# Stick-breaking suffix sums: the summand in two halves, two heads in one product

## The diff under test

The masked softplus is split once more: ScalarE copies it into an fp32r tile (high half) and VectorE subtracts that to get the low half, in spare parts of `hh`, `hl`, `a_hi` and `a_lo` (`t_parts`). The triangle and the ones are copied to fp32r once. The suffix products then read fp32r operands, both heads of a group in one product: three products for the high half and three for the low one, added up in PSUM. Both heads' first 256 sums now lie in bank 6 and their last 128 in bank 7, so VectorE subtracts them in two instructions, and TensorE waits for both.

```diff
--- before.py
+++ after.py
@@ -57,7 +57,7 @@
 AT = {
     "diff": dict(scores=(5, 6, 9, 10, 17, 18, 21, 22), turn=(8, 9, 12, 13, 20, 21, 24, 25),
                  values=(11, 12, 13, 14, 23, 24, 25, 26), back=(13, 14, 15, 16, 25, 26, 27, 28)),
-    "stick": dict(scores=(5, 6, 9, 10, 17, 18, 21, 22), suffix=(8, 9, 12, 13, 20, 21, 24, 25),
+    "stick": dict(scores=(5, 6, 9, 10, 17, 18, 21, 22), parts=(7, 8, 11, 12, 19, 20, 23, 24), suffix=(8, 9, 12, 13, 20, 21, 24, 25),
                   values=(11, 12, 14, 15, 24, 25, 26, 27)),
     "slide": dict(scores=(5, 6, 8, 9, 10, 11, 12, 13), turn=(8, 9, 11, 12, 13, 14, 15, 16),
                   values=(9, 10, 12, 14, 14, 15, 16, 17)),
@@ -199,8 +199,8 @@
         w_hi = sb("w_hi", [P, RING, BE], F32R)
         w_lo = sb("w_lo", [P, RING, BE], F32R)
         x = sb("x", [P, KC, T])
-        a_hi = [sb(f"a_hi{i}", [P, KC, T], F32R) for i in range(2)]
-        a_lo = [sb(f"a_lo{i}", [P, KC, T], F32R) for i in range(2)]
+        a_hl = [sb(f"a_hl{i}", [P, 2, KC, T], F32R) for i in range(2)]
+        a_hi, a_lo = [t[:, 0, :, :] for t in a_hl], [t[:, 1, :, :] for t in a_hl]
         qT = sb("qT", [P, KC, T])
         kT = sb("kT", [P, KC, T])
         v = sb("v", [P, QB, D])
@@ -212,6 +212,8 @@
         ident = sb("ident", [P, P])
         ones = sb("ones", [P, P])
         upper = sb("upper", [P, P])
+        upper_r = sb("upper_r", [P, P], F32R)
+        ones_r = sb("ones_r", [P, P], F32R)
         r_all = sb("r_all", [P, 2, T])
         sd = sb("sd", [P, T])
         rT = sb("rT", [P, QB])
@@ -341,6 +343,9 @@
         t_ln = sem("t_ln")
         sp_sum = sem("sp_sum")
         sp_ready = sem("sp_ready")
+        s_exact = sem("s_exact")
+        t_hi_ready = sem("t_hi_ready")
+        t_lo_ready = sem("t_lo_ready")
         cs_done = sem("cs_done")
         z_less = sem("z_less")
         a_exp = sem("a_exp")
@@ -419,6 +424,14 @@
         def of_group(ap, g):
 
             return ap[:, 2 * (g % 4):2 * (g % 4) + 2, :]
+
+        def t_parts(g):
+
+            if g % 2 == 0:
+                return [t[:, 0:3, :].rearrange("p a b -> p (a b)").rearrange("p (s k) -> p s k", s=2) for t in (hh, hl)]
+            a, c = (1, KC - 3) if g < 7 else (0, 0)
+            return [t[:, c:c + 3, :].rearrange("p a b -> p (a b)").rearrange("p (s k) -> p s k", s=2)
+                    for t in (a_hi[a], a_lo[a])]
 
         def taken_of(ph, typ, j):
 
@@ -710,9 +723,17 @@
                 act.wait_ge(t_step, 2 * g + 2)
                 act.activation(t, t, ACT.Ln, bias=1.0).then_inc(t_ln, 1)
 
+            def t_hi(g):
+                act.wait_ge(sp_ready, g + 1)
+                if g >= 2:
+                    act.wait_ge(cs_done, g - 1)
+                if g == 7:
+                    act.wait_ge(blocks_done, ph["n"] + N)
+                act.activation(t_parts(g)[0], of_group(tbuf, g), ACT.Copy).then_inc(t_hi_ready, 1)
+
             def weights_of(g):
                 z = of_group(zbuf, g)
-                act.wait_ge(z_less, g + 1)
+                act.wait_ge(z_less, 2 * g + 2)
                 act.activation(z, z, ACT.Exp).then_inc(a_exp, 1)
 
             def stick_hi(g):
@@ -779,8 +800,14 @@
                 act.wait_ge(back_done, 8 * ph["diff"] + g + 1)
                 act.activation(a_hi[a][:, g, :], PS[:, back_bank(g), 0:T], ACT.Copy, scale=sub).then_inc(act_hi[a], 1)
 
+            if form == "stick":
+                act.wait_ge(s_const, 3)
+                act.activation(upper_r[:, :], upper[:, :], ACT.Copy).then_inc(s_exact, 1)
+                act.activation(ones_r[:, :], ones[:, :], ACT.Copy).then_inc(s_exact, 1)
             for h in range(2 * (N + 4)):
                 i, b = h // 2, ph["n"] + h // 2
+                if form == "stick" and h in at["parts"]:
+                    t_hi(at["parts"].index(h))
                 if form == "diff":
                     if h in at["turn"]:
                         copy_turned(at["turn"].index(h))
@@ -1246,14 +1273,17 @@
 
                 def suffix(g):
 
-                    pe.wait_ge(sp_ready, g + 1)
+                    pe.wait_ge(t_lo_ready, g + 1)
+                    if g == 0:
+                        pe.wait_ge(s_exact, 2)
                     if g >= 1:
-                        pe.wait_ge(z_less, g)
-                    for s in range(2):
-                        t, o = tbuf[:, 2 * (g % 4) + s, :], PS[:, 6 + s, :]
-                        pe.matmul(o[:, 0:T], upper[:, :], t[:, 0:T], start=True, stop=False, skip_group_check=True)
-                        pe.matmul(o[:, P:T], ones[:, :], t[:, T:3 * P], start=False, stop=True, skip_group_check=True)
-                        ins = pe.matmul(o[:, T:3 * P], upper[:, :], t[:, T:3 * P], start=False, stop=True,
+                        pe.wait_ge(z_less, 2 * g)
+                    near, far = PS[:, 6, :].rearrange("p (s t) -> p s t", s=2), PS[:, 7, 0:T].rearrange("p (s t) -> p s t", s=2)
+                    for e, t in enumerate(t_parts(g)):
+                        pe.matmul(near, upper_r[:, :], t[:, :, 0:T], start=e == 0, stop=False, skip_group_check=True)
+                        pe.matmul(near[:, :, P:T], ones_r[:, :], t[:, :, T:3 * P], start=False, stop=e == 1,
+                                  skip_group_check=True)
+                        ins = pe.matmul(far, upper_r[:, :], t[:, :, T:3 * P], start=e == 0, stop=e == 1,
                                         skip_group_check=True)
                     ins.then_inc(cs_done, 1)
 
@@ -1800,7 +1830,14 @@
                 def less_suffix(g):
                     z = of_group(zbuf, g)
                     dve.wait_ge(cs_done, g + 1)
-                    dve.tensor_tensor(z, z, PS[:, 6:8, 0:3 * P], ALU.subtract).then_inc(z_less, 1)
+                    near, far = pairs(PS[:, 6, :]), pairs(PS[:, 7, 0:T])
+                    dve.tensor_tensor(z[:, :, 0:T], z[:, :, 0:T], near, ALU.subtract).then_inc(z_less, 1)
+                    dve.tensor_tensor(z[:, :, T:3 * P], z[:, :, T:3 * P], far, ALU.subtract).then_inc(z_less, 1)
+
+                def t_lo(g):
+                    dve.wait_ge(t_hi_ready, g + 1)
+                    hi, lo = t_parts(g)
+                    dve.tensor_tensor(lo, of_group(tbuf, g), hi.bitcast(F32), ALU.subtract).then_inc(t_lo_ready, 1)
 
                 def stick_lo(g):
                     dve.wait_ge(act_hi[a], 8 * ph["out_fill"] + g + 1)
@@ -1843,12 +1880,16 @@
                         if h - 1 in at["scores"]:
                             combine(at["scores"].index(h - 1))
                     elif form == "stick":
+                        if h in at["parts"] and at["parts"].index(h) % 2:
+                            t_lo(at["parts"].index(h))
                         if h in at["suffix"]:
                             less_suffix(at["suffix"].index(h))
                         if h in at["values"]:
                             stick_lo(at["values"].index(h))
                         if h - 1 in at["scores"]:
                             sum_soft_plus(at["scores"].index(h - 1))
+                        if h in at["parts"] and at["parts"].index(h) % 2 == 0:
+                            t_lo(at["parts"].index(h))
                     else:
                         if h in at.get("pool", ()):
                             pool_lo(at["pool"].index(h))
```

## What the kernel has to compute

```python
def stick_breaking_attention(h, w_qkv):
    ...
    def block(args):
        qb, start = args
        q_pos = start + jnp.arange(BLOCK)
        strict = k_pos[None, :] < q_pos[:, None]
        z = jnp.einsum('bqhd,bkhd->bhqk', qb, k).astype(jnp.float32) * scale
        log_1m_beta = jnp.where(strict, jax.nn.log_sigmoid(-z), 0.0)
        between = lax.cumsum(log_1m_beta, axis=3, reverse=True) - log_1m_beta
        a = jnp.where(strict, jnp.exp(jax.nn.log_sigmoid(z) + between), 0.0)
        return jnp.einsum('bhqk,bkhd->bqhd', a.astype(v.dtype), v)
```

## Baseline

| | before |
|---|---|
| median of 3 runs | 1784.57 us |
| profiled execution, time and span | 1784.35 us, 1782.6 us |
| TensorE busy | 1763.1 us, 99% |
| VectorE busy | 1249.8 us, 70% |
| ScalarE busy | 1001.0 us, 56% |
| GpSimd busy | 82.2 us, 5% |
| granted TensorE clock | 0.997 |
| suffix products, first and last start | 345.5 us, 420.5 us |

### One profiled run, no edit

How to read it: one execution, slowest core, us unless ns; L and a number is a source line. 1 busy time by engine, 2 the same in 40 slices (tenths; PEclk the granted TensorE clock), 3 DMA queues, 4 the chain that set the end, 5 groups by cost and what they waited for, 6 DMA issues and landing times.

```text
span 1782.6 us, 35585 instructions
## 1 busy us (share of the span) xinstructions
PE 1763.1 (99%) x14304; PEld 1719.1 (96%) x14304; DVE 1249.8 (70%) x1811; ACT 1001.0 (56%) x1494; POOL 82.2 (5%) x138
## 2 busy tenths in 40 slices
PE   8999999999999999999999999999999999999998
PEld 7999999999999998999999999999999999999997
DVE  7667868766787886787876687798555776565555
ACT  5676555655655566655566755566443655355343
POOL 2000000011000013000000000003000020000000
PEclk9999999999999999999999999999999999999999
DMA  9445655543565545565554456556555544436552
GB/s 298 151 143 159 198 187 161 182 139 122 166 203 182 168 168 166 166 202 182 167 191 139 147 175 204 181 176 199 187 181 178 167 165 140 167 111 204 180 179 93
DMA packets 238423, 306.34 MB, mean 172 GB/s; under 512 B 13698, under 2 KB 212916, under 8 KB 238268
## 3 DMA queue, kind: packets, MB, share of 16 engines
q1 hardware_dynamic: 236692, 300.27, 51.9%
q0 software_dynamic: 1504, 4.28, 0.7%
q10 hardware_dynamic: 104, 0.07, 0.0%
HBM read 303.53 MB, written 1.07 MB: 171 GB/s over the span
## 4 chain that ended last, share of the span: by engine, by line
PE 94%; ACT 3%; DVE 2%; issue 1%; DMA 0%; DVEq 0%; ACTq 0%
PE ps L1002 29%; PE ps L1003 29%; PE ps L1004 29%; PE ps L1167 1%; ACT sb_w_hi L831 1%; DVE sb_w_lo L1544 1%; PE ps L1187 0%; PE ps L1254 0%; PE ps L1217 0%; PE ps L1204 0%; PE ps L1159 0%; PE ps L1015 0%; PE ps L1281 0%; DMA sb_work<-in_x 0%; PE ps L1242 0%
## 5 line engine op out<-in xcount | busy, mean ns | idle before, releaser
L1002 PE MATMUL ps<-sb_a_hi,sb_w_hi 128*128 128x256 f32 x3120 | 894.0, 287 | 6.9 <-ACT sb_a_hi L878 3.1
L1003 PE MATMUL ps<-sb_a_lo,sb_w_hi 128*128 128x256 f32 x3120 | 884.3, 283 | 0.0
L1004 PE MATMUL ps<-sb_a_hi,sb_w_lo 128*128 128x256 f32 x3120 | 884.1, 283 | 0.0
L1544 DVE TENSOR_TENSOR sb_w_lo<-sb_raw,sb_w_hi 128x2048 fp32r<-128x2048 f32 x283 | 646.8, 2291 | 328.8 <-ACT sb_w_hi L831 328.5
L831 ACT ACTIVATE sb_w_hi<-sb_raw 128x2048 fp32r<-128x2048 f32 x283 | 538.3, 1906 | 242.8 <-PE ps L1004 233.9
L1002 PEld LDWEIGHTS ps<-sb_a_hi,sb_w_hi 128*128 128x128 f32 x3120 | 599.7, 192 | 16.5 <-issue 10.1
L1003 PEld LDWEIGHTS ps<-sb_a_lo,sb_w_hi 128*128 128x128 f32 x3120 | 599.9, 192 | 0.8
L1004 PEld LDWEIGHTS ps<-sb_a_hi,sb_w_lo 128*128 128x128 f32 x3120 | 599.8, 192 | 0.0
L1002 PE MATMUL ps<-sb_hh,sb_w_hi 128*128 128x256 f32 x912 | 257.1, 282 | 0.0
L1003 PE MATMUL ps<-sb_hl,sb_w_hi 128*128 128x256 f32 x912 | 256.8, 282 | 0.0
L1004 PE MATMUL ps<-sb_hh,sb_w_lo 128*128 128x256 f32 x912 | 256.6, 281 | 0.0
(11 more groups left out here) (232 smaller groups left out, 1435.1 us busy)
## 6 DMA issues: line engine op xcount, KB each, us to landing
sb_raw<-in_ffn_w_up SPq DMA_DIRECT2D x102, 1024.0 KB, 5.4
sb_raw<-in_ffn_w_down SPq DMA_DIRECT2D x66, 1024.0 KB, 4.9
sb_raw<-in_da_w_qkv SPq DMA_DIRECT2D x24, 1024.0 KB, 6.4
sb_raw<-in_ffn_w_gate SPq DMA_DIRECT2D x22, 1024.0 KB, 5.3
sb_raw<-in_w_o SPq DMA_DIRECT2D x16, 1024.0 KB, 4.9
sb_raw<-in_sb_w_qkv SPq DMA_DIRECT2D x12, 1024.0 KB, 5.2
sb_raw<-in_xa_wkv SPq DMA_DIRECT2D x8, 1024.0 KB, 5.3
sb_raw<-in_w_in SPq DMA_DIRECT2D x8, 1024.0 KB, 5.6
```

The lines of the kernel that those rows point to most:

```text
L1002: pe.matmul(o, hi1, hi2, start=start, stop=False, skip_group_check=True)
L1003: pe.matmul(o, hi1, lo2, start=False, stop=False, skip_group_check=True)
L1004: return pe.matmul(o, lo1, hi2, start=False, stop=stop, skip_group_check=True)
L1544: dve.tensor_tensor(w_lo[:, a % RING, :], raw[:, a % RING, :], w_hi[:, a % RING, :].bitcast(F32), ALU.subtract).then_inc(lo_ready, 1)
```

## A guess before measuring

TensorE, busy for 99% of the span, was taken to set the time. Eight groups 0.8 us shorter give 6.4 us, less 1.8 us of stalls: 4.6 us off, predicted 1780.0 us, range 1777.6 to 1782.8.

## On the chip

The kernel needs nearly the same time, 0.19% less.

| | before | after |
|---|---|---|
| median of 20 runs each | 1785.12 us | 1781.68 us |
| ratio of the times, 95% interval | | 0.9981 [0.9974, 0.9988] |
| span of the profiled execution | 1782.6 us | 1779.8 us |
| TensorE busy | 1763.1 us, 99% | 1755.8 us, 99% |

The change takes 3.4 us off, 0.19%. TensorE is still busy for 99% of the span.

A forecast was written before the change was run, and what follows sets the result against it.

The forecast's parts named there:

- The products' cost: TensorE's suffix groups: 2,048 columns as eight 0.12 us portions, 0.96 us, replace about 1.75 us; 0.8 us less in 8 groups, 6.4 us.
- The added work: Per group: ScalarE copies 768 columns (0.84 us), VectorE subtracts 768 (0.95 us), subtracting the sums takes 0.16 us more; neither engine full.
- Two waits of 0.9 us: Before a pair's second group, sums taken at 350.2 us, wanted at 349.3: TensorE stalls 0.9 us, again starting the heads' second half.
- The way to a slower kernel: Each group's low half 1 us or more late for TensorE: 8 waits of 1 us, ending near 1788 us; slower, chance 0.06.
- I expect none there: In the other two pairs, value products or waits give VectorE room, so no TensorE stall was expected.

## Afterwards

### Why the prediction was right, and where it fell short

The forecast was 1780.0 us, that is 4.6 us off, with a range of 1777.6 to 1782.8; 20 runs gave a median of 1781.68, 3.4 us off. Direction and mechanism held, and the gain was a quarter smaller than forecast. At 0.19% it lies just within the bound of 0.2%. I had put a chance of 0.72 on more than that and 0.22 on less, so the less likely case came in.

**Main cause of the outcome.** TensorE is busy for 99% of the span, so a shorter group of suffix products (the products of two heads that form their suffix sums) shortens the kernel. The group fell from 1.67 to 0.93 us in TensorE's queue, and the first product behind it from 0.21 to about 0.12 us, eight times. With nothing in its way that is worth 6.55 us, measured between the layer's first score products and its last value products when the weight splits were put one half step later (1777.9 us in all). As the change was made it brings 3.46 us on the same distance, because TensorE now waits three times (0.87, 1.12 and 0.87 us) for VectorE to take the sums of the group before. VectorE takes them late because a weight split of 2.3 us and the new low half stand ahead of them in its queue; in the wait of 1.12 us GpSimd's mask, which took 3.48 us, holds the low half up further.

**The products' cost: right.** I took 2,048 columns at 0.12 us for 256, 0.96 us a group in place of 1.75 (with what the group costs the product behind it), 6.4 us in all; measured were 0.93 us a group and 6.55 us in all. The Trainium skill, "FP8 and Floating Point Precision", section TensorE Precision Notes, says that true FP32 takes four passes through the array. This case's trace is near that: 256 float32 columns took 0.43 us (345.46 to 345.89 before), 3.6 times the 0.12 us of 256 fp32r columns. The new form needs two products, for the high and the low half, in place of four passes.

**Both heads in one product: not priced apart, and it is over half of the gain.** With the halves kept but each product cut by head, the group took 1.31 us and the kernel 1783.89 us; the distance over the layer was 2.07 us longer than with the change. A set of one product of 256 columns and two of 128 took 0.34 us, 0.113 us each, where by columns alone it would be 0.24. Their weight loads start 0.11 to 0.12 us apart whatever the columns of the product. The Trainium skill, "TensorE: Matmul & The Clock Gate", section LDWEIGHTS (loading the stationary operand), gives P / 1.2 ns for P columns of weights, 107 ns for 128. The 113 ns measured here from start to start stand close to that, though the row of one load lasts 0.19 us.

**The added work: nearly free by itself, but it uses up the room.** I had said that neither ScalarE nor VectorE is full, but that the order counts. With all the copies and low halves in place and the old float32 products, the layer took 0.37 us more than before and the kernel 1785.52 us, no difference that can be told from the 1784.73 us of the kernel before. But VectorE, which had taken the first group's sums 1.72 us ahead of the next group's start, was now only 0.16 us ahead. The added passes took 1.56 us of the room, and a group that is 0.83 us shorter turns what is missing into a wait: TensorE starts 0.14 us after VectorE's last row ends (350.96 to 351.10), which makes 1.56 + 0.83 + 0.14 - 1.72 = 0.81 us of the measured 0.87. From the rows before, the shorter group alone would have stayed within the 1.72 us; no run shows that.

**Two waits of 0.9 us: right in place, cause and size.** The eight groups come in four pairs. I had forecast a wait before the second group of the first pair, and again where the second half of the heads starts: ScalarE's copy pushes the weight split back, and the split and the next low half stand between VectorE and the sums. The trace has 0.87 us at both, and they vanish when the split is moved behind the sums. The way to a slower kernel that I had named, a low half too late for its own group each time, did not come: the first low half ended at 346.24 us, 0.19 us ahead of its products, where I had 0.15.

**"I expect none there": the step that failed.** For the second and the fourth pair I had said that value products or waits give VectorE room. That held for the fourth pair and failed for the second. The forecast had no term for GpSimd's mask, which took 0.77 us there before. In the changed kernel it falls beside two VectorE passes with no gap between them, the new low half and the weight split, and takes 3.48 us. The high half behind it waits 3.09 us, and TensorE loses 1.12 us. With the mask of the summand left out, this wait alone vanished and the layer became 1.17 us shorter, while the two waits of 0.87 us stayed. The three waits also cost a slower first product each, 0.31 in place of 0.22 us. Together: 2.86 + 0.27 = 3.13 us lost where I had put 1.8, and 6.55 - 3.13 = 3.42, against 3.46 us measured. The trace before had a warning: another pair of these masks took 1.88 us there, beside a weight split.

Why a mask of 0.77 us took 3.48 us: its first half ended 0.3 us after the low half's pass, and its second half ended 0.3 us after the weight split's; the split in turn took 2.49 us beside the mask and 2.29 us without it. In the kernel before, the second mask started about 0.1 us ahead of the split, and it was the split that took longer, 2.46 us. In these rows the two engines take turns, instruction by instruction. The Trainium skill, "SBUF — State Buffer", section Who interferes with whom, says that a VectorE instruction with two SBUF inputs contends with a GpSimd instruction that reads SBUF, that the ports they share are an exclusive lock, and that the order of issue decides who blocks. By that rule both passes hold GpSimd off, as both read two tiles in SBUF; the trace agrees.

### What to carry to other kernels

When an engine with no slack gets faster, ask for each thing that it waits for how early it came, and take off both what the added work delays it and the time now saved. Here the sums were free 1.72 us early; the added passes took 1.56 us and the shorter products 0.83 us, and nearly half of the possible gain (3.09 of 6.55 us) went into the order of another engine's queue; moving a 2.3 us piece of work that nobody needed soon behind the two that TensorE needed next brought it back. A new VectorE pass over two SBUF tiles also lengthens a GpSimd instruction that falls beside it, so GpSimd's old durations can't be carried over. And when products share their weights, put their columns into one product first: in this kernel's fp32r products, each with a weight load of its own, the cost hardly fell below 0.11 us when the columns fell from 256 to 128.

### What the runs showed that was not expected

A GpSimd mask of 128x256 elements ran 0.4 us alone and up to 2.45 us beside VectorE passes that read two SBUF tiles; a pair of them took 3.48 us when two such passes came back to back, but 1.43 us when a gap of 0.6 us stood between the passes.

A product of 128 columns can start 0.06 us ahead of its successor, and the next product of 256 columns then takes 0.17 us in place of 0.12: the time saved on the columns is given back at once, while the weight loads keep starting 0.11 to 0.12 us apart.

After a wait of about 0.9 us the first product of 512 columns took 0.31 us up to the next start, against 0.22 us in a running queue, with the granted clock at 1.00 in the stretches of 20 us around it.
